# Down-projection pieces of a seven-product FFN: four buffers, earlier loads, residual in parts, differences on GpSimd

## The chip, the cores and the metric

One core of a Trainium2 chip runs the whole program in one launch. The metric is device time in microseconds of that core; lower is better. Five engines work side by side and meet at semaphores: TensorE (PE), VectorE (DVE), ScalarE (ACT), GpSimd (POOL), and SyncE (SP), which here only waits and issues DMAs.

## The reference

Two transformer-like blocks run in turn over 1024 tokens of width 1024, in float32. The change touches the feed-forward part of the second block alone, and the end of what stands before it:

```
x = x + (gate_a * y_a + gate_b * y_b) @ w_out[i]
h = rmsnorm_2(x, g_ffn[i])
x = x + jnp.square(jax.nn.relu(h @ w_ffn_up[i])) @ w_ffn_down[i]     # 1024 -> 4096 -> 1024
ple_gate = jax.nn.sigmoid(rmsnorm_2(x, g_ple[i]) @ w_ple_gate[i])
x = x + ple_gate * (p[i] @ w_ple_proj[i])
return rmsnorm_2(x, g_final)
```

## The kernel before

**Arithmetic.** Each float32 operand is split into a part `hi` that TensorE takes exactly (ACT copies it) and a rest `lo` (DVE subtracts), and a product is three matmuls of 128x512: hi·hi, hi·lo, lo·hi. Both FFN matmuls are done by a scheme of seven products of halves in place of eight, so sums and differences of weight blocks and of activations are formed first. In the code the products are numbered n = 0 to 6.

**Up projection.** 16 column pairs q (0 to 15). Pair 0 is done plainly: L3555 to L3557 run over k = 0 to 7 for four tiles, and k = 0 needs the `lo` of parts 0 and 3 of the activations `xu`, k = 1 those of parts 1 and 6 (EARLY is three quarters of the depth, LATE the last). These EARLY parts are written by `mix2_vector` (L3398 to L3403): four steps of `xu.add` that make sums (each waits for a matmul group of the projection before), then `plain_lo` for parts 0, 1, 6, 3. Pairs 1 to 15 go by seven products of 12 matmuls each (L884 to L887), in the order of `up_order`: (1,0) (1,1) (1,2) (1,3) (1,4) (2,0) (1,5) (1,6) (2,1) ..., the last ones being (14,4) (15,0) (14,5) (14,6) (15,1) to (15,6). Every engine's program walks the same list. In it
- ACT copies products 0, 2, 4 to `kept` (L3643) and makes the `hi` of the next pair's weights;
- DVE adds `kept` to a bank (`f_sum`, product 1, 4, 6) or scales the bank (product 5), makes the `lo` of the next pair's weights, at n = 3 makes the weight sums of the pair after that (`add_all`: four 128x512 operations), and three places later squares the positive part (`f_end`, L193). TensorE waits before product 6 for `f_sum` of product 4;
- GpSimd multiplies products 1, 4, 6 by `rs` (one 128x512 operation each);
- four differences of the seven activations of a pair, `f_differences`, are made by DVE, two at a time, and those of pair 0 at places 4 and 5 of the list, after `f_sum`;
- SP stores the seven results of a pair to DRAM (`store`, 0.25 MB each).

**Down projection.** 28 pieces i, four for each of seven products in the order n = 0, 3, 2, 6, 4, 1, 5. A piece has weights `w` (1 MB), moving activations `x` (1 MB, read back from the stores), and where the weights are a sum or difference (pieces 4 to 19) a second weight block (1 MB) in one of three `w_second` buffers. ACT makes `hi` of both, DVE first the sum in `w_second`, then `lo` of `w` and of `x`. TensorE does 48 matmuls a piece. The sums of pieces 4 to 7 and the differences of 8 to 11 are also stored (`keep`, 1 MB) and read again by later pieces. `w`, `x` have three buffers. All loads and stores are issued by SP, in the order of its program, on one queue. After the last store has landed, its loop is, for i = 0, 1, ...: wait for TensorE's end of piece i; `second_free(i + 3)`; load piece i + 3; at i = 0 load the residual h (4 MB) into `hT2`; `keep(i + 2)`. `second_free(j)` waits, from the fourth sum on, until the `w_second` buffer of three sums earlier has been read by DVE and, where that piece is one of 4 to 11, its `keep` has landed:

```
before = self.sums.index(i) - len(self.second) if i in self.sums else -1
if before >= 0:
    j = self.sums[before]
    q.wait_ge(*self.V.of(self.name, "w lo", j))
    if j in self.saved:
        q.wait_ge(*self.stores[self.saved.index(j) % 2].of(self.name, "kept", self.saved.index(j)))
```

At the first pieces: weights 0 are loaded after product (13,6), moving 0 at list place (15,1) behind that place's store (L3505), weights 1, moving 1 and piece 2 after the list (L3508 to L3513), then six stores of pair 15, then the loop. After the last piece of a product DVE adds the bank to `hT2`.

Of the kernel before, what the change touches and what calls it, by code (L numbers as in the profile page):

```python
# [10 lines left out]
ALU = mybir.AluOpType  # L11
# [3 lines left out]
P = 128  # L15
L = 1024
# [181 lines left out]
class Memory:  # L198
# [51 lines left out]
    def lay_out(self):  # L250
# [133 lines left out]
        self.x_spare = [at(o, "spare", [P, n, HALF]) for o, n in ((66, 3), (87, 1))]  # L384
        self.w_sets = self.weights_at(((87, 91), (20, 28), (0, 4)))
        self.x_sets = self.weights_at(((36, 32), (12, 24), (16, 8)))
        self.w_second = [at(40 + 4 * i, "w_second", [P, 2048]) for i in range(3)]
# [3 lines left out]
        self.rs_b = at(60, "rs", [P, L])  # L391
        self.pT, self.w_proj = (at(40 + 4 * i, n, [P, 2, L]) for i, n in enumerate(("pT", "w_proj")))
        self.ple_tmp = [at(s, "ple_tmp", [P, HALF]) for s in (48, 49, 50, 51)]
        self.w_ple = self.weights((78, 52, 86, 32))
        self.rows_out = [[at(4 * n + 2 * q, "rows_out", [P, HALF]) for q in range(2)] for n in range(SJ)]
# [169 lines left out]
class Sets:  # L565
# [33 lines left out]
    def load_weights(self, q, i):  # L599
        n, g = self.pieces[i]  # L600
        parts = self.WEIGHTS[n]
        for dst, part in zip((self.flat(self.w[0], i), self.other(i) if len(parts) > 1 else None), parts[0::2]):
            if isinstance(part, str):
                q.wait_ge(*self.kept(part, g))
                src = self.stored(part, g)
            else:
                src, dst = self.source(part, g), dst.rearrange("p (j c) -> p j c", c=HALF)
            q.dma_start(dst, src).then_inc(*self.loaded[i % 3].up(self.name, i, by=16))

    def load_moving(self, q, i):  # L610
        n, g = self.pieces[i]
        q.dma_start(self.flat(self.x[0], i).rearrange("p (j t) -> p j t", t=HALF),
                    self.moving(n, g)).then_inc(*self.loaded[i % 3].up(self.name, i, by=16))

# [22 lines left out]
    def landed(self, e, i):  # L637
        e.wait_ge(*self.loaded[i % 3].of(self.name, i))

# [72 lines left out]
def build(nc, a, out):  # L712
# [2640 lines left out]
    def mix2_vector(v):  # L3353
# [43 lines left out]
        landed(v, d_h2)  # L3397
        for step in range(4):  # L3398
            v.wait_ge(*T.of("op", (1, 1, 3, 5)[step]))
            xu.add(v, 0, step, EARLY, spare=mem.x_spare[0])  # L3400
        v.wait_ge(*xu.summed(0))
        for n in (0, 1, 6, 3):
            xu.plain_lo(v, 0, n, EARLY)  # L3403
        yield from residual(6)
# [39 lines left out]
    def down_weights(part, g):  # L3444
        row, col = part
        return a["w_ffn_down_2"][0][g * 8 * P:(g + 1) * 8 * P, col * 512:col * 512 + 512].rearrange(
            "(j r p) c -> r p j c", r=2, p=P)[row]

    dn = Sets("down2", [(4 * g, 4) for g in range(UP_PAIRS // 4)], down_weights,
              lambda what, g: ws_dram[0 if what == "sum" else 1, g],  # L3450
              lambda n, g: f_dram[n, g * 4 * P:(g + 1) * 4 * P, :].rearrange("(j p) t -> p j t", p=P),
              (mem.w_sets, mem.x_sets, mem.w_second), d_seven[1:] + d_seven[:1], d_moving, S2.T, S2.V, S2.A, S2.V)
    LAST = len(dn.pieces) - 1
# [12 lines left out]
    def ffn2_sync(q):  # L3466
        T, V = S2.T, S2.V

        def store(q_, m):
            n, e = F_STORED[m]  # L3470
            m_all = 7 * q_ + m
            q.wait_ge(*(V.of("f", q_, m if m < 3 else m + 1)))
# [6 lines left out]
        wu.load(q, 2, up_block(2))  # L3479
        for k, (u, n) in enumerate(up_order):  # L3480
            if k >= 4:
                before = up_order[k - 4]
# [18 lines left out]
            if (u, n) == (LAST_UP, 1):  # L3501
                q.wait_ge(*T.of("up2", u, 0))
                for m in range(7 * (LAST_UP - 1) - NG, 7 * (LAST_UP - 1)):
                    q.wait_ge(*f_landed(m))
                dn.load_moving(q, 0)  # L3505
            yield
        q.wait_ge(*T.of("up2", LAST_UP, 2))
        dn.load_weights(q, 1)  # L3508
        q.wait_ge(*T.of("up2", LAST_UP, 4))
        dn.load_moving(q, 1)  # L3510
        q.wait_ge(*T.of("up2", LAST_UP, 6))
# [165 lines left out]
    def ffn2_vector(v):  # L3677
# [36 lines left out]

        def f_differences(q, steps):

            for step in steps:
                v.wait_ge(*V.of("f", q, 3 if step == 0 else 3 + step))
                if step == 0:
                    f_free(q, 4)  # L3720
                if step == 2:
                    f_free(q, 5)
                if step == 3:
                    v.wait_ge(*f_landed(7 * q))
                out, x, y = ((4, 1, 3), (3, 3, 0), (5, 1, 3), (0, 2, 5))[step]
                tt(v, f_tile(q, out), f_tile(q, x), f_tile(q, y), ALU.subtract).then_inc(*V.up("f", q, 4 + step))

        def less_lo(part, js):
# [21 lines left out]
        for k, (q, n) in enumerate(up_order):  # L3750
# [20 lines left out]
            if k in (4, 5):  # L3771
                f_differences(0, (2 * k - 8, 2 * k - 7))
            if k >= 3:
                f_end(*up_order[k - 3])
            for late in (4, 5):
                if k >= late and up_order[k - late][1] == 6:
                    f_differences(up_order[k - late][0], (2 * late - 8, 2 * late - 7))
            if (q, n) == (LAST_UP, 4):
# [3 lines left out]
        for n in (4, 5, 6):  # L3782
            f_end(LAST_UP, n)
        f_differences(LAST_UP, range(4))
        for i in range(LAST + 1):
# [7 lines left out]
            if set_end(i):  # L3793
                if n == 0:
                    v.wait_ge(*d_h2b[1].total())
                for p in range(4):
# [17 lines left out]
    def ffn2_gpsimd(g):  # L3814
        V, A, G = S2.V, S2.A, S2.G
        for k, (q, n) in enumerate(up_order):
            if n in (1, 4, 6):
                e = F_PIECES[n]
# [372 lines left out]
```

## Time and profile before

| | us |
|---|---|
| median of 3 runs | 2908.89 (2907.97 to 2910.61) |
| profiled execution | 2907.16 |
| its span | 2905.3 |
| TensorE busy | 2764.3 (95%) |
| DVE busy | 1605.2 (55%) |
| ACT busy | 864.9 (30%) |
| GpSimd busy | 356.4 (12%) |
| DMA bytes | 341.76 MB, mean 118 GB/s |

The span is the profiled execution without what lies around it (1.9 us). Busy shares are means over stages of different kinds; in the touched stages, from 2100 us to 2760 us of the span, they differ much from the means, so the rows below are taken by stage. An engine's busy time holds time in which an instruction has begun and is held up.

### The profile page before, as it was taken

To read this page: it belongs to the slowest core of one execution; us is meant where nothing else is said; L and a number is where in the kernel's file an instruction comes from. 1 tells how busy PE (TensorE), PEld (TensorE's weight loads), DVE (VectorE), ACT (ScalarE), POOL (GpSimd) and SP (SyncE) were. 2 spreads that over 40 slices of the span, in tenths; PEclk is the share of its full clock that TensorE was granted. 3 is DMA by queue.
4 is the path that set the end of the run, shared out by engine and by line. 5 is a ranking of instruction groups with operands and counts; after the bars stand their busy time and mean duration, and the time that the engine had idled before them with its cause. 6 is when DMAs were issued, how large, how long until landed. Compare 5 with 4: busy or idle time off the path is not lost.

```text
span 2905.3 us, 37488 instructions
## 1 busy us (share of the span) xinstructions
PE 2764.3 (95%) x15516; PEld 2236.9 (77%) x15516; DVE 1605.2 (55%) x2076; ACT 864.9 (30%) x1154; POOL 356.4 (12%) x326
## 2 busy tenths in 40 slices
PE   6889999999999999999989899989999998899998
PEld 5677878888888888887778667668878887788876
DVE  6996433232323354535644576655389885576464
ACT  4143312111111141114444443242342322233422
POOL 2000101000000101000000701203112221000021
PEclk9899999999999999999999999989999999999999
DMA  4051011111111112334556323425234445996411
GB/s 182 19 135 66 29 59 45 57 44 46 57 44 48 55 36 106 132 131 131 154 168 184 106 59 118 146 91 185 73 109 160 156 149 200 372 336 241 160 59 58
DMA packets 268312, 341.76 MB, mean 118 GB/s; under 512 B 63120, under 2 KB 177680, under 8 KB 265200
## 3 DMA queue, kind: packets, MB, share of 16 engines
q1 hardware_dynamic: 268144, 339.36, 34.9%
q8 instruction: 124, 2.03, 0.3%
q14 instruction: 44, 0.36, 0.0%
HBM read 241.41 MB, written 98.14 MB: 117 GB/s over the span
## 4 chain that ended last, share of the span: by engine, by line
PE 81%; DVE 9%; DMA 3%; ACT 3%; issue 2%; SPq 1%; POOL 1%; DVEq 0%; ACTq 0%; POOLq 0%
PE bank L858 14%; PE bank L860 14%; PE bank L859 14%; PE bank L3595 3%; PE bank L3597 3%; PE bank L3596 3%; PE bank L884 3%; PE bank L885 3%; PE bank L887 3%; PE bank L2086 2%; PE bank L2789 2%; PE bank L2087 2%; PE bank L2088 2%; DMA w_raw<-f_scratch 1%; DVE w_lo L183 1%
## 5 line engine op out<-in xcount | busy, mean ns | idle before, releaser
L858 PE MATMUL bank<-op_hi,w_hi 128*128 128x512 f32 x1312 | 513.3, 391 | 1.6 <-DVE gates L919 1.5
L859 PE MATMUL bank<-op_lo,w_hi 128*128 128x512 f32 x1312 | 511.5, 390 | 0.0
L860 PE MATMUL bank<-op_hi,w_lo 128*128 128x512 f32 x1312 | 511.5, 390 | 0.0
L183 DVE TENSOR_TENSOR w_lo<-w_raw,w_hi 128x2048 fp32r<-128x2048 f32 (+3 forms) x127 | 271.9, 2150 | 204.9 <-ACT w_hi L455 142.1
L858 PEld LDWEIGHTS bank<-op_hi,w_hi 128*128 128x128 f32 x1312 | 247.0, 188 | 53.4 <-issue 2.2
L860 PEld LDWEIGHTS bank<-op_hi,w_lo 128*128 128x128 f32 x1312 | 246.9, 188 | 51.7
L859 PEld LDWEIGHTS bank<-op_lo,w_hi 128*128 128x128 f32 x1312 | 247.0, 188 | 51.4 <-issue 0.2
L455 ACT ACTIVATE w_hi<-w_raw 128x2048 fp32r<-128x2048 f32 (+2 forms) x83 | 141.4, 1710 | 217.4 <-DMA w_raw<-in_w_in 100.2
L183 DVE TENSOR_TENSOR hT<-hT,bank 128x512 f32<-128x512 f32 x156 | 102.3, 684 | 167.6 <-PE bank L860 157.0
L3595 PE MATMUL bank<-w_hi,w_hi 128*128 128x512 f32 x448 | 176.6, 394 | 13.9 <-DVE w_lo L183 13.9
L183 POOL TENSOR_TENSOR sq_sum<-sq_sum,sq 128x1024 f32<-128x1024 f32 (+1 forms) x34 | 72.6, 2135 | 872.2 <-ACT sq L695 870.6
L3596 PE MATMUL bank<-w_lo,w_hi 128*128 128x512 f32 x448 | 175.6, 392 | 0.0
L3597 PE MATMUL bank<-w_hi,w_lo 128*128 128x512 f32 x448 | 175.5, 392 | 0.0
L884 PE MATMUL bank<-hi,hi 128*128 128x512 f32 x420 | 165.1, 393 | 4.7 <-ACT kept L3643 3.4
L183 POOL TENSOR_TENSOR f_lo<-h_tmp,f_hi 128x512 fp32r<-128x512 f32 x44 | 65.7, 1514 | 616.3 <-ACT f_hi L1753 616.3
L858 PE MATMUL bank<-f_hi,w_hi 128*128 128x512 f32 x352 | 137.6, 391 | 3.2 <-POOL f_lo L183 3.2
L860 PE MATMUL bank<-f_hi,w_lo 128*128 128x512 f32 x352 | 137.7, 391 | 0.0
L859 PE MATMUL bank<-f_lo,w_hi 128*128 128x512 f32 x352 | 137.6, 391 | 0.0
L183 DVE TENSOR_TENSOR h_tmp<-bank,rs 128x512 f32<-128x512 f32 x44 | 30.2, 686 | 171.2 <-PE bank L860 157.4
L3595 PEld LDWEIGHTS bank<-w_hi,w_hi 128*128 128x128 f32 x448 | 85.0, 190 | 34.2 <-DVE w_lo L183 16.7
L2086 PE MATMUL bank<-op_hi,w_hi 128*128 128x512 f32 x256 | 105.8, 413 | 1.7 <-DVE w_lo L183 1.7
L183 DVE TENSOR_TENSOR gates<-bank,rs 128x512 f32<-128x512 f32 x46 | 31.2, 691 | 133.9 <-PE bank L860 133.9
(516 smaller groups left out, 5408.4 us busy)
## 6 DMA issues: line engine op xcount, KB each, us to landing
f_scratch<-f_out SPq DMA_DIRECT2D x112, 256.0 KB, 2.0
w_raw<-f_scratch SPq DMA_DIRECT2D x28, 1024.0 KB, 9.6
w_raw<-in_w_ffn_down SPq DMA_DIRECT2D x24, 1024.0 KB, 5.4
record<-record_scratch SPq DMA_DIRECT2D x16, 1024.0 KB, 5.2
block<-in_w_ffn_up SPq DMA_DIRECT2D x16, 1024.0 KB, 5.4
w_raw<-in_w_in SPq DMA_DIRECT2D x13, 1024.0 KB, 5.8
w_second<-in_w_ffn_down SPq DMA_DIRECT2D x12, 1024.0 KB, 9.5
w_raw<-in_w_gate SPq DMA_DIRECT2D x11, 1024.0 KB, 5.1
```

Of the source, the lines that this page charges most:

```text
L183: return e.tensor_tensor(out, x, y, op)
L455: s.activation(self.flat(self.hi, i), self.flat(self.raw, i), ACT.Copy).then_inc(*self.hi_done.up(i))
L858: t.matmul(ps[:], hi[:, k, wc], x[0][:, k, xc], start=n == 0, stop=False)
L859: t.matmul(ps[:], hi[:, k, wc], x[1][:, (k + turn) % KD, xc], start=False, stop=False)
L860: last = t.matmul(ps[:], lo[:, k, wc], x[0][:, k, xc], start=False, stop=n == kt - 1)
L884: t.matmul(ps[:], w.hi(q, n)[:, j, :], x.hi(i, n)[:, j, :], start=start, stop=False, skip_group_check=more)
L885: t.matmul(ps[:], w.hi(q, n)[:, j, :], x.part(i, n, lo=1)[:, j, :], start=False, stop=False, skip_group_check=more)
L887: last = t.matmul(ps[:], w.part(q, n, lo=1)[:, j, :], x.hi(i, n)[:, j, :], start=False, stop=end, skip_group_check=more)
L2086: t.matmul(ps[:], hi[:, k, :], op[0][:, k, hs(half)], start=k == 0, stop=False)
L3595: t.matmul(ps[:], w[0][:, j, wc], x[0][:, j, :], start=start, stop=False, skip_group_check=more)
L3596: t.matmul(ps[:], w[0][:, j, wc], x[1][:, j, :], start=False, stop=False, skip_group_check=more)
L3597: last = t.matmul(ps[:], w[1][:, j, wc], x[0][:, j, :], start=False, stop=stop, skip_group_check=more)
```

## The change

- The weights and moving activations of the down pieces get a fourth buffer; `w_second` keeps three. `RINGS = 4` replaces 3 in SP's loop: at i it now waits for the end of piece i, `second_free(i + 4)`, and loads piece i + 4. Piece 3 is loaded right after the last store has landed.
- Moving 0, weights 1 and moving 1 are loaded inside the list, at (14,5), (15,4), (15,6), ahead of the stores of those places.
- The residual is loaded in four parts of 1 MB, at i = 0, 2, 6, 13.
- `f_differences` moves from DVE to GpSimd: pair 0 at place 4, pair q - 1 at (q,3), pair 15 after the list, each before GpSimd's own multiplication of that place.
- In `mix2_vector` the `lo` of parts 0, 3, 6 is made ahead of the fourth sum, that of part 1 after it.
- The buffers of the gate weights, `pT` and `w_proj` of the part that follows move, and the gate weights are loaded one at i = 23, two at i = 24, in place of two at i = 22.

```diff
-        self.w_sets = self.weights_at(((87, 91), (20, 28), (0, 4)))
-        self.x_sets = self.weights_at(((36, 32), (12, 24), (16, 8)))
+        self.w_sets = self.weights_at(((87, 91), (20, 28), (0, 4), (52, 56)))
+        self.x_sets = self.weights_at(((36, 32), (12, 24), (16, 8), (78, 82)))
...
-        self.pT, self.w_proj = (at(40 + 4 * i, n, [P, 2, L]) for i, n in enumerate(("pT", "w_proj")))
+        self.pT, self.w_proj = (at(78 + 4 * i, n, [P, 2, L]) for i, n in enumerate(("pT", "w_proj")))
...
-        self.w_ple = self.weights((78, 52, 86, 32))
+        self.w_ple = self.weights_at(((40, 44), (87, 91), (32, 36), (52, 56)))
...
         for step in range(4):
+            if step == 3:
+                v.wait_ge(*xu.summed(0, 0, 2))
+                for n in (0, 3, 6):
+                    xu.plain_lo(v, 0, n, EARLY)
             v.wait_ge(*T.of("op", (1, 1, 3, 5)[step]))
             xu.add(v, 0, step, EARLY, spare=mem.x_spare[0])
         v.wait_ge(*xu.summed(0))
-        for n in (0, 1, 6, 3):
-            xu.plain_lo(v, 0, n, EARLY)
+        xu.plain_lo(v, 0, 1, EARLY)
...
+    RINGS, BACK, BACK_FOR = 4, (0, 2, 6, 13), (0, 3, 2, 5)
...
         for k, (u, n) in enumerate(up_order):
+            if (u, n) == (LAST_UP - 1, 5):
+                q.wait_ge(*T.of("up2", LAST_UP, 0))
+                dn.load_moving(q, 0)
+            if (u, n) == (LAST_UP, 4):
+                q.wait_ge(*T.of("up2", LAST_UP, 2))
+                dn.load_weights(q, 1)
+            if (u, n) == (LAST_UP, 6):
+                q.wait_ge(*T.of("up2", LAST_UP, 4))
+                dn.load_moving(q, 1)
...
+        for i in range(3, RINGS):
+            dn.load_weights(q, i)
+            dn.load_moving(q, i)
         for i in range(LAST + 1):
-            if i + 3 <= LAST:
+            if i + RINGS <= LAST:
                 q.wait_ge(*T.of("down2", i))
-                dn.second_free(q, i + 3)
-                dn.load_weights(q, i + 3)
-                dn.load_moving(q, i + 3)
-            if i == 0:
-                q.dma_start(hT2[:], h2_dram.rearrange("(k p) t -> p k t", p=P)).then_inc(*d_h2b[1].up(by=16))
-            if 0 <= i + 2 <= LAST:
+                dn.second_free(q, i + RINGS)
+                dn.load_weights(q, i + RINGS)
+                dn.load_moving(q, i + RINGS)
+            if i in BACK:
+                k = BACK.index(i)
+                if k:
+                    q.wait_ge(*d_h2b[1].of("back", k - 1))
+                col, half = AT[BACK_FOR[k]]
+                q.dma_start(hT2[:, 4 * col:4 * col + 4, hs(half)], h2_dram[4 * col * P:4 * (col + 1) * P, hs(half)].rearrange(
+                    "(k p) t -> p k t", p=P)).then_inc(*d_h2b[1].up("back", k, by=16))
+            if i + 2 <= LAST:
                 dn.keep(q, i + 2)
-            if i == LAST - 5:
-                wt_p.load(q, 2)
+            if i == LAST - 4:
+                wt_p.load(q, 1)
+            if i == LAST - 3:
+                q.wait_ge(*T.of("down2", i))
+                wt_p.load(q, 3)
...
+        def f_differences(q):
+            for step in range(4):
+                g.wait_ge(*(V.of("f", q, 3) if step == 0 else G.of("f", q, 3 + step)))
...
+                out, x, y = ((4, 1, 3), (3, 3, 0), (5, 1, 3), (0, 2, 5))[step]
+                tt(g, f_tile(q, out), f_tile(q, x), f_tile(q, y), ALU.subtract).then_inc(*G.up("f", q, 4 + step))
         for k, (q, n) in enumerate(up_order):
+            if k == 4:
+                f_differences(0)
+            if n == 3 and q > 1:
+                f_differences(q - 1)
...
+        f_differences(LAST_UP)
```

## Rows read from the trace of the kernel before

**Rows 1.** Stretch: length, PE, PEld, DVE, ACT, POOL busy (instructions), PEclk, DMA share, GB/s.

```profile
2200.00:2300.00 100.00, 100.00 (x443) 82.81 (x442) 88.47 (x125) 29.57 (x52) 25.67 (x16) 1.00 0.45 159
2400.00:2500.00 100.00, 83.53 (x338) 67.55 (x337) 54.59 (x48) 27.21 (x22) 7.95 (x5) 0.90 0.69 263
2480.00:2490.00 10.00, 7.14 (x32) 5.58 (x30) 2.41 (x2) 2.13 (x2) 0.00 (x0) 1.00 1.05 409
```

**Rows 2.** Timeline of PE: start, duration, instruction, [idle before <- releaser].

```profile
2113.38 0.47 PE L3555 MATMUL bank<-hi,hi 128*128 128x512 f32 x1 [3.30 <-DVE block_lo L183]
...
2162.11 0.50 PE L884 MATMUL bank<-hi,hi 128*128 128x512 f32 x1 [1.35 <-DVE f_out L183]
...
2426.89 0.80 PE L884 MATMUL bank<-hi,hi 128*128 128x512 f32 x1 [3.37 <-ACT kept L3643]
...
2452.09 0.77 PE L3595 MATMUL bank<-w_hi,w_hi 128*128 128x512 f32 x1 [5.76 <-DVE w_lo L183]
...
2494.47 0.76 PE L3595 MATMUL bank<-w_hi,w_hi 128*128 128x512 f32 x1 [7.34 <-DVE w_lo L183]
```

**Rows 3.** The same view right after two idle times of PE.

```profile
2112.00:2116.00 4.00, 2.62 (x12) 2.19 (x13) 3.62 (x5) 1.49 (x2) 0.00 (x0) 1.00 0.21 80
2426.00:2428.00 2.00, 1.10 (x3) 0.92 (x4) 1.03 (x2) 0.84 (x2) 0.26 (x1) 0.50 0.00 0
```

**Rows 4.** Timeline of DVE before the plain product.

```profile
2104.68 1.76 DVE L183 TENSOR_TENSOR sum<-block,sum 128x1536 f32<-128x1536 f32 x1 [2.20 <-PE bank L860]
2106.47 6.76 DVE L183 TENSOR_TENSOR block_lo<-block,hi 128x1536 fp32r<-128x1536 f32 x4
```

**Rows 5.** Timeline of POOL at 2150 and 2437 us.

```profile
2150.40 1.67 POOL L183 TENSOR_TENSOR f_out<-f_out,rs 128x512 f32<-128x512 f32 x1 [27.71 <-ACT rs L924]
...
2437.68 1.29 POOL L183 TENSOR_TENSOR f_out<-f_out,rs 128x512 f32<-128x512 f32 x1 [8.28 <-DVE f_out L183]
```

**Rows 6.** Timeline of DVE in the same stretch, and at 2286 us.

```profile
2150.82 0.69 DVE L183 TENSOR_TENSOR f_out<-bank,rs 128x512 f32<-128x512 f32 x1
2151.54 1.08 DVE L193 SCALAR_TENSOR_TENSOR f_out<-f_out 128x512 f32<-128x512 f32 x1
...
2158.59 0.68 DVE L183 TENSOR_TENSOR sum<-block 128x512 f32<-128x512 f32 x1
...
2161.37 0.68 DVE L183 TENSOR_TENSOR f_out<-bank,kept 128x512 f32<-128x512 f32 x1
...
2286.06 0.69 DVE L183 TENSOR_TENSOR block_lo<-block,hi 128x512 fp32r<-128x512 f32 x1 [2.23 <-ACT hi L555]
```

**Rows 7.** Timeline of DVE at the start of the down projection.

```profile
2453.78 2.87 DVE L183 TENSOR_TENSOR f_out<-f_out,f_out 128x512 f32<-128x512 f32 x4
...
2485.48 2.29 DVE L183 TENSOR_TENSOR w_second<-w_raw,w_second 128x2048 f32<-128x2048 f32 x1 [11.08 <-DMA w_raw<-f_scratch]
```

**Rows 8.** Timeline of ACT before the last up products.

```profile
2422.65 1.91 ACT L647 ACTIVATE w_hi<-w_raw 128x2048 fp32r<-128x2048 f32 x1 [3.92 <-DMA w_raw<-f_scratch]
```

**Rows 9.** Timeline of SP's issues.

```profile
2416.24 0.37 SPq L612 DMA_DIRECT2D w_raw<-f_scratch  x1
...
2458.88 0.38 SPq L608 DMA_DIRECT2D w_raw<-in_w_ffn_down  x1
...
2507.12 0.37 SPq L608 DMA_DIRECT2D w_raw<-in_w_ffn_down  x1
...
2508.70 0.73 SPq L622 DMA_DIRECT2D w_sums_scratch<-w_second  x1
...
2617.84 0.37 SPq L608 DMA_DIRECT2D w_raw<-in_w_ffn_down  x1
```

**Rows 10.** DMA issues of 2500 to 2510 us, with KB each and us to landing.

```profile
w_raw<-in_w_ffn_down SPq DMA_DIRECT2D x1, 1024.0 KB, 5.2
...
w_raw<-f_scratch SPq DMA_DIRECT2D x1, 1024.0 KB, 10.6
w_sums_scratch<-w_second SPq DMA_DIRECT2D x1, 1024.0 KB, 12.6
```

More of the change, by code:

```diff
@@ L607, in load_weights @@
                 src, dst = self.source(part, g), dst.rearrange("p (j c) -> p j c", c=HALF)
-            q.dma_start(dst, src).then_inc(*self.loaded[i % 3].up(self.name, i, by=16))
+            q.dma_start(dst, src).then_inc(*self.loaded[i % len(self.loaded)].up(self.name, i, by=16))
     def load_moving(self, q, i):
@@ L612, in load_moving @@
         q.dma_start(self.flat(self.x[0], i).rearrange("p (j t) -> p j t", t=HALF),
-                    self.moving(n, g)).then_inc(*self.loaded[i % 3].up(self.name, i, by=16))
+                    self.moving(n, g)).then_inc(*self.loaded[i % len(self.loaded)].up(self.name, i, by=16))
     def keep(self, q, i):
@@ L637, in landed @@
     def landed(self, e, i):
-        e.wait_ge(*self.loaded[i % 3].of(self.name, i))
+        e.wait_ge(*self.loaded[i % len(self.loaded)].of(self.name, i))
     def raw(self, i):
@@ L3451, in build @@
               lambda n, g: f_dram[n, g * 4 * P:(g + 1) * 4 * P, :].rearrange("(j p) t -> p j t", p=P),
-              (mem.w_sets, mem.x_sets, mem.w_second), d_seven[1:] + d_seven[:1], d_moving, S2.T, S2.V, S2.A, S2.V)
+              (mem.w_sets, mem.x_sets, mem.w_second), d_seven[1:] + d_seven[:1] + [d_xb], d_moving, S2.T, S2.V, S2.A, S2.V)
     LAST = len(dn.pieces) - 1
@@ L3471, in store @@
             m_all = 7 * q_ + m
-            q.wait_ge(*(V.of("f", q_, m if m < 3 else m + 1)))
+            q.wait_ge(*(V.of("f", q_, m) if m < 3 else S2.G.of("f", q_, m + 1)))
             if m_all >= NG:
@@ L3500, in ffn2_sync @@
                 wu.load(q, 3, up_block(3))
[L3501 to L3505, printed above, removed]
             yield
[L3507 to L3510, printed above, removed]
         q.wait_ge(*T.of("up2", LAST_UP, 6))
@@ L3713, in f_plain @@
             stt(v, x, x, 0.0, x, ALU.max, ALU.mult).then_inc(*V.up("f", 0, e))
[L3715 to L3726, printed above, removed]
         def less_lo(part, js):
@@ L3770, in ffn2_vector @@
                 wu.add_all(v, q + 2)
-            if k in (4, 5):
-                f_differences(0, (2 * k - 8, 2 * k - 7))
             if k >= 3:
                 f_end(*up_order[k - 3])
-            for late in (4, 5):
-                if k >= late and up_order[k - late][1] == 6:
-                    f_differences(up_order[k - late][0], (2 * late - 8, 2 * late - 7))
             if (q, n) == (LAST_UP, 4):
@@ L3783, in ffn2_vector @@
             f_end(LAST_UP, n)
-        f_differences(LAST_UP, range(4))
         for i in range(LAST + 1):
@@ L3793, in ffn2_vector @@
             if set_end(i):
-                if n == 0:
-                    v.wait_ge(*d_h2b[1].total())
+                if n in BACK_FOR:
+                    v.wait_ge(*d_h2b[1].of("back", BACK_FOR.index(n)))
                 for p in range(4):
@@ L3815, in ffn2_gpsimd @@
         V, A, G = S2.V, S2.A, S2.G
+        def f_differences(q):
+            for step in range(4):
+                g.wait_ge(*(V.of("f", q, 3) if step == 0 else G.of("f", q, 3 + step)))
+                if step == 0 and q > 1:
+                    g.wait_ge(*f_landed(7 * (q - 2) + F_BEFORE[4]))
+                if step == 2 and q > 1:
+                    g.wait_ge(*f_landed(7 * (q - 2) + F_BEFORE[5]))
+                if step == 3:
+                    g.wait_ge(*f_landed(7 * q))
+                out, x, y = ((4, 1, 3), (3, 3, 0), (5, 1, 3), (0, 2, 5))[step]
+                tt(g, f_tile(q, out), f_tile(q, x), f_tile(q, y), ALU.subtract).then_inc(*G.up("f", q, 4 + step))
         for k, (q, n) in enumerate(up_order):
+            if k == 4:
+                f_differences(0)
+            if n == 3 and q > 1:
+                f_differences(q - 1)
             if n in (1, 4, 6):
```

## The prediction

> **What bounds the kernel now.** I read busy time by stretch first, then the timeline of each engine where TensorE falls short. In the up projection TensorE is never idle for long: 443 matmuls of 128x512 in 100 us, all at full clock, 0.2257 us each, while DVE is 88% busy there [rows 1]. A product of 12 matmuls is 2.71 us, a pair of seven 19.0 us, a down piece of 48 is 10.84 us. From 2400 to 2500 us there are only 338 matmuls, so 105 x 0.2257 = 23.7 us are lost. The timeline of PE names 3.37 + 5.76 + 7.34 = 16.5 us of it as idle time ahead of product (15,5), piece 1 and piece 4; the other 7.2 us, 2.4 per stall, are matmuls at the lower of the two clock levels [rows 2]: after the idle 3.37 us the granted clock was 0.50 (1.2 GHz), after another of 3.30 us at 2113 us it stayed 1.00 (2.4 GHz) [rows 3]. Two more stalls lie before, 3.30 us ahead of the plain product and 1.35 us ahead of product (1,6) at 2162.11 [rows 2]. So 21 us of idle time and 7 us of clock are all that the touched stages can give back.
>
> **1. Parts 0, 3, 6 ahead of the fourth sum.** TensorE came to the plain product at 2113.38 - 3.30 = 2110.1 and waited for part 3, the last of four `lo` [rows 2]. DVE had idled 2.20 us before the fourth sum and then made four `lo` in 6.76 us, 1.66 each [rows 4]. Begun at 2102.5, parts 0, 3, 6 are done by 2107.5, the sum by 2109.2, part 1 by 2110.9. k = 0 needs only 0 and 3, and its 12 matmuls run until 2112.8, so part 1 is in time. All of the stall goes; next in line is the LATE part, which DVE brings 2.2 us earlier while TensorE needs it six steps of 2.71 us later. **-3.3 us.**
>
> **2. Differences by GpSimd.** Does GpSimd cost DVE anything? At 2150.40 a GpSimd multiplication began and took 1.67 us, until 2152.07; at 2437.68, with DVE idle, the same took 1.29 [rows 5]. Beside it DVE's `f_out<-bank,rs`, with one input in PSUM, took its usual 0.69 us; the next one, both inputs in SBUF, ended only at 2152.6 in place of 2152.2, held until GpSimd was done [rows 6]. So I read: each holds the other off for its whole operation, and a DVE operation that meets one at its worst loses 1.2 us.
>
> The Trainium skill (SBUF — State Buffer, "Who interferes with whom") says that a DVE instruction with two SBUF inputs and a GpSimd one that reads SBUF exclude each other, and that the one which issued second is fully blocked. These rows agree. Its sentence "Issue order, not op shape, decides who blocks" would allow DVE to keep the port, its next instruction being queued; the rows show GpSimd getting in between two DVE operations. By the first reading item 3 costs 4.7 us, by the second nothing.
>
> In a steady pair DVE loses at most 4 x 1.2 = 4.8 us and saves its four differences. These took 2.87 us in a row [rows 7]. The net, up to 1.9 us, falls into an idle time of 2.2 us a pair, where DVE waits for ACT [rows 6], and `f_sum` reads PSUM and isn't held. **0 us**; if DVE fell behind by 0.3 us a pair, 14 pairs would give +4, which I keep for the range.
>
> **3. The one place without cover.** Pair 0's differences go out at place 4, as soon as pair 0's fourth activation is done at about 2158.1. On DVE the four sums of `add_all` follow right then, 2158.59 to 2161.37, and behind them `f_sum` of (1,4), for which TensorE waits before (1,6) [rows 2, 6]. Before, these differences came after `f_sum`. Four GpSimd operations alternate with four sums: 4 x 1.18 = 4.7 us later. Bounds: 0 (DVE keeps the port) and 4 x 1.29 = 5.2. I take 4.7: the operations have equal sizes and kinds as those of the rows. The stall grows to 6 us, and as after 5.76 us the clock will have fallen: +2.3 as above (0 to 2.4). **+7.0 us.** DVE has fewer operations behind it, so (2,6) is in time.
>
> **4. Start of the down projection** (times on the old axis, items 1 and 3 shift them alike). Product (15,4) ended at 2426.89 - 3.37 = 2423.5. TensorE waited since ACT's copy of it stood behind the split of piece 0, whose moving part was issued at 2416.24 and let ACT start only at 2422.65 [rows 8, 9]. Now it is issued behind product (15,0) and the store of pair 14's first result, at about 2410.5, lands by 2417, and ACT splits piece 0 from 2418.7 to 2422.5. The copy is in time: (15,5) starts at 2424.3, (15,6) at 2427.0, done 2429.7. DVE has `f_sum`, `f_end`, one wait of 1.3 us for GpSimd and twice 2.2 us of `lo` to do from 2424.3: piece 0 starts at 2431.4, ends 2442.3. Piece 1's moving part is issued behind three stores at 2427.5, lands 2433.5, is split by 2440: no stall. Piece 2 follows at 2453.2, piece 3 is due at 2464.1.
>
> **5. Last store.** `f_end` of the last products stands behind piece 1's split and ends at 2441.8. Four differences on GpSimd, 1.29 each, alternate with piece 2's `lo` (2.2 each, twice): 9.7 us, where DVE took 2.87 after 2453.78 [rows 7]. Last store issued 2451.5, landed 2.2 us later; SP's loads start at 2453.8, before at 2458.88 [rows 9]. Two loads from an idle queue end 7.9 us after (5.2 for the first [rows 10], then 2.6 each: 1.049 MB at the 409 GB/s of 2480 to 2490 us [rows 1]). From landing to the first matmul piece 4 took 2494.47 - 2485.48 = 9.0 us, 2.3 of it the sum [rows 2, 7]. Piece 3 can start at 2453.8 + 7.9 + 6.6 = 2468.3, **4.2 us late**, ends 2479.1.
>
> **6. Fourth buffer, three `w_second`.** Here is the term that decides. At i SP now needs `second_free(i + 4)`: `keep(i + 1)` landed. That store was issued in turn i - 1 behind piece i + 3's three loads. DMAs of the one queue land in order: of four begun at 2507.12 the third load landed at 2508.08 + 10.6 = 2518.7, the `keep` issued at 2508.70 at 2521.3 [rows 9, 10]. So a turn can't be shorter than loads and `keep` together from an empty queue: 14.2 us by that case, 5.2 + 3 x 2.6 = 13.0 as the least. A piece on TensorE is 10.84. Before, `second_free(i + 3)` asked for `keep(i)`, a turn older, and the queue was never empty.
> When does it begin? Until `keep(4)` 14 MB are queued without a gap (2 for piece 3, 3 each for 4, 5, 6, two parts of the residual, itself): 2453.8 + 5.2 + 13 x 2.56 = 2492.3, while piece 3 ends at 2479.1. Turn 3 starts there, turns 4 to 10 each 13.8 later, one with 2.6 for a residual part: turn 10 at 2591.5. Piece 14's load lands 10.5 later, it starts 9.0 after that, at 2611.0, ends 2621.9. Before, piece 14 ended at 2617.84 (SP's load of that turn waits for it) [rows 9]. With up to 2.7 us of lowered clock in the last piece, +1 taken: **+5.0 us** from 2400 to here, in place of the 20 us that the removed stalls promise. With 13.0 a turn it is -1, with 14.2 +8. Pieces 4 to 6 run without a stall; from piece 7 or 8 on each waits some 3 us. Behind piece 14 no `keep` is left and all is as before.
>
> The Trainium skill (SBUF — State Buffer, "Summary: rules for kernel authors") would have HBM loads reckoned at about 358 GB/s. This trace shows 409 over ten microseconds. At 358, 2.9 us a MB, `keep(4)` would land 5 us later and the sum would be about +12 more.
>
> **7. The rest.** Residual parts are needed at the ends of pieces 7, 11 and 27, all loaded 30 us and more ahead: 0. The gate weights come with 30 us in hand: 0; without that cover a load of 1 MB costs its 5.2 us [rows 10].
>
> **Sum.** -3.3 + 0 + 7.0 + 5.0 = +8.7 us on 2907.2 of the profiled execution: 2915.9. That execution lies 1.7 us under the median, so 2917.5.
>
> **Rivals.**
> A. *The keep isn't in the way* (faster). If a `keep` landed beside the loads, or turns were 11 us, pieces would follow without a gap from 2468.3: piece 14 ends 2468.3 + 12 x 10.84 = 2598.4, -19.4 us; with items 1 and 3 -15.7: 2893. For it: DMA was busy to 1.05 and a fourth buffer is what hides latency; against: the order of landing [rows 10]. 20%.
> B. *DVE keeps the port at pair 0.* Item 3 falls away: +1.7 us, 2910.6. For it: DVE's next instruction is always queued. Against: [rows 5, 6]. 15%.
> C. *Both.* -22.7: 2886. 5%.
> D. *Steady pairs fall behind too, or turns are longer* (slower): +4 and +3 more, 2925. It decides once DVE's loss passes the 2.2 us of idle time, or where a `keep` of 8 KB rows slows the loads. 12%.
> Forecast 48%.
>
> **Numbers.** No change is what lies within 0.2%, 2903.1 to 2914.7. Faster: A and C, 25%. Same: B and the low end of the forecast (turns of 13.0), 20%. Slower: 55%. The range reaches from A to D, 2892 to 2926; the forecast's own is 2911 to 2922.
>
> **What would show it.** Right: no idle time of PE at the plain product; about 6 us before (1,6), four GpSimd differences interleaved with the sums before it; (15,5) reached without a stall; SP waiting for the `keep` in turns 3 to 10, its turns 13 to 14 us apart; PE idle some 3 us before each of pieces 8 to 14. Wrong: turns of 10.9 us, or a sum and a difference side by side at full speed.

## The result, and the profile after

The changed kernel took 2920.98 us (median of 5 runs, 2917.53 to 2924.27), the kernel before 2907.97 beside it (2907.14 to 2910.61): a ratio of 1.0047, 95% interval 1.0035 to 1.0058. By the medians it is 13.0 us slower, by the ratio 13.7, clearly more than no change. The profiled execution has a span of 2918.8 us against 2905.3.

The windows of the changed kernel, with the columns of [rows 1]:

```profile
2200.00:2300.00 100.00, 100.00 (x443) 82.86 (x442) 88.38 (x100) 29.94 (x53) 60.75 (x39) 1.00 0.45 157
...
2400.00:2500.00 100.00, 92.24 (x395) 75.26 (x394) 62.15 (x43) 32.25 (x25) 32.01 (x18) 0.97 0.71 259
2500.00:2600.00 100.00, 85.10 (x351) 68.56 (x350) 47.78 (x25) 22.32 (x12) 0.00 (x0) 0.93 0.84 296
2600.00:2700.00 100.00, 95.94 (x411) 78.65 (x410) 67.84 (x40) 40.83 (x22) 0.00 (x0) 0.97 0.78 286
```

And two stretches of the kernel before that the rows ahead of the prediction left out:

```profile
2500.00:2600.00 100.00, 99.16 (x435) 80.82 (x434) 66.66 (x39) 30.30 (x18) 0.00 (x0) 1.00 0.93 342
2600.00:2700.00 100.00, 100.00 (x443) 82.81 (x442) 61.09 (x33) 37.09 (x20) 0.00 (x0) 1.00 0.68 250
```

The stretch from 2400 holds 57 matmuls more than before, the next one 84 fewer and the one from 2600 another 32 fewer: 59 fewer in all, 13.3 us at 0.2257 each. What the start of the down projection gained was lost right behind it, where the DMA engines at first moved less (296 GB/s for 342). PE's timeline names the places, as [rows 2] did:

```profile
2161.12 0.79 PE L884 MATMUL bank<-hi,hi 128*128 128x512 f32 x1 [5.29 <-DVE f_out L183]
...
2425.18 0.50 PE L884 MATMUL bank<-hi,hi 128*128 128x512 f32 x1 [0.69 <-ACT kept L3658]
...
2433.25 0.47 PE L3610 MATMUL bank<-w_hi,w_hi 128*128 128x512 f32 x1 [2.33 <-DVE w_lo L183]
...
2470.91 0.77 PE L3610 MATMUL bank<-w_hi,w_hi 128*128 128x512 f32 x1 [4.74 <-DVE w_lo L183]
...
2530.70 0.76 PE L3610 MATMUL bank<-w_hi,w_hi 128*128 128x512 f32 x1 [2.76 <-DVE w_lo L183]
...
2546.27 0.47 PE L3610 MATMUL bank<-w_hi,w_hi 128*128 128x512 f32 x1 [2.89 <-DVE w_lo L183]
...
2578.21 0.77 PE L3610 MATMUL bank<-w_hi,w_hi 128*128 128x512 f32 x1 [8.01 <-DVE w_lo L183]
...
2606.72 0.77 PE L3610 MATMUL bank<-w_hi,w_hi 128*128 128x512 f32 x1 [3.41 <-DVE w_lo L183]
```

There is none at the plain product, where 3.30 us stood. Stalls of 2.8 to 8.0 us stand among pieces 8 to 14. Behind all four some matmuls ran at the lower clock level: behind three from the first matmul on (0.76 or 0.77 us), behind the one at 2546.27 from the seventh on (0.63 us each). Two smaller stalls (1.18 and 0.65 us, pieces 12 and 14) are not shown. The longest is at piece 11, loaded by the turn that came 17.8 us after the one before it, with a residual part between. What SP waited for, from 2400 to 2760 us (total, times, longest), is the clearest single row:

```profile
SPq L631 <- DMA w_sums_scratch<-w_second: 98.9, 8, 13.6
```

L631 is the wait in `second_free` for a `keep`. Before, the same wait came to 4.1 us in all. SP's issues:

```profile
2456.20 0.38 SPq L608 DMA_DIRECT2D w_raw<-in_w_ffn_down  x1
...
2496.03 0.37 SPq L608 DMA_DIRECT2D w_raw<-in_w_ffn_down  x1
...
2510.05 0.33 SPq L608 DMA_DIRECT2D w_raw<-w_sums_scratch  x1
...
2525.61 0.33 SPq L608 DMA_DIRECT2D w_raw<-w_sums_scratch  x1
...
2539.84 0.33 SPq L608 DMA_DIRECT2D w_raw<-w_sums_scratch  x1
...
2557.66 0.33 SPq L608 DMA_DIRECT2D w_raw<-w_sums_scratch  x1
...
2601.68 0.37 SPq L608 DMA_DIRECT2D w_raw<-in_w_ffn_down  x1
```

From turn 3 (2496.03) on they are 14.0, 15.6, 14.2, 17.8 (with a residual part), then 14.1, 14.0, 15.9 us apart, 105.65 in all, where a piece on TensorE is 10.84. The four DMAs of the turn at 2525.61, with KB and us to landing:

```profile
w_raw<-w_sums_scratch SPq DMA_DIRECT2D x1, 1024.0 KB, 4.8
w_second<-in_w_ffn_down SPq DMA_DIRECT2D x1, 1024.0 KB, 7.1
w_raw<-f_scratch SPq DMA_DIRECT2D x1, 1024.0 KB, 10.7
w_sums_scratch<-w_second SPq DMA_DIRECT2D x1, 1024.0 KB, 12.6
```

Counted from their own issue times they landed at 2530.4, 2533.1, 2537.2 and 2539.7, one after the other; SP's next turn began at 2539.84, on the last of them.

### The profile page after: what moved, and what is told of

The parts are those of the page before. It is cut to its first block, busy times and chain, and to the rows that moved or that the text cites. A ratio compares the mean times of both kernels' runs of the same rounds, so it can differ in the third digit from the quotient of the medians.

```text
span 2918.8 us, 37491 instructions
## 1 busy us (share of the span) xinstructions
PE 2769.0 (95%) x15516; PEld 2241.3 (77%) x15516; DVE 1602.9 (55%) x2012; ACT 864.7 (30%) x1154; POOL 461.1 (16%) x390
## 4 chain that ended last, share of the span: by engine, by line
PE 79%; DVE 8%; DMA 5%; ACT 3%; issue 2%; SPq 2%; POOL 1%; DVEq 0%; ACTq 0%; POOLq 0%
PE bank L858 14%; PE bank L860 14%; PE bank L859 14%; DMA w_sums_scratch<-w_second 4%; PE bank L884 3%; PE bank L885 3%; PE bank L887 3%; PE bank L3610 2%; PE bank L3611 2%; PE bank L3612 2%; PE bank L2086 2%; PE bank L2789 2%; PE bank L2088 2%; PE bank L2087 2%; PE bank L3046 1%
## 5 line engine op out<-in xcount | busy, mean ns | idle before, releaser
L183 POOL TENSOR_TENSOR f_out<-f_out,f_out 128x512 f32<-128x512 f32 x64 | 102.4, 1600 | 100.0 <-DVE f_out L193 96.2
```

The costliest lines, as they stand in the source:

```text
L183: return e.tensor_tensor(out, x, y, op)
```

## The experiments

The theory to test: a `keep` lands only behind the three loads queued ahead of it, SP waits for it before it loads again, and so turns take 14 us and more; besides, GpSimd's differences cost DVE 1 us each wherever DVE has no idle time. Rivals: four piece buffers or residual parts are bad in themselves, the amount of data is the limit, or GpSimd costs in every pair. Each kernel was timed in 5 rounds beside the kernel before; ratios are to that.

| kernel | median us | ratio to before | interval |
|---|---|---|---|
| the change | 2920.98 | 1.0047 | 1.0035 to 1.0058 |
| four_second | 2890.66 | 0.9942 | 0.9929 to 0.9954 |
| keep_pool | 2897.96 | 0.9959 | 0.9947 to 0.9972 |
| three_rings | 2898.78 | 0.9969 | 0.9957 to 0.9980 |
| second_whole | 2900.99 | 0.9974 | 0.9963 to 0.9985 |
| dve_diff | 2909.20 | 1.0003 | 0.9995 to 1.0012 |
| reorder_only | 2904.30 | 0.9983 | 0.9974 to 0.9992 |
| second_late0 | 2890.31 | 0.9934 | 0.9922 to 0.9947 |
| second_dve | 2880.61 | 0.9906 | 0.9892 to 0.9919 |
| first_pool | 2887.29 | 0.9923 | 0.9911 to 0.9935 |
| steady_pool | 2882.80 | 0.9909 | 0.9895 to 0.9922 |
| last_pool | 2883.02 | 0.9917 | 0.9903 to 0.9930 |
| early_end | 2883.21 | 0.9913 | 0.9900 to 0.9927 |

**four_second: take what SP waits for away.**

```diff
-        self.w_second = [at(40 + 4 * i, "w_second", [P, 2048]) for i in range(3)]
+        self.w_second = [at(s, "w_second", [P, 2048]) for s in (40, 44, 48, 95)]
```

> The changed kernel with a fourth w_second buffer, nothing else. Theory (the loads wait for a keep that stands behind the loads of the turn before): no such wait is left, turns are 10.9 us, no stall of PE between piece 4 and piece 14; piece 14 ends near 2604 us of the span in place of 2632, so 27 us less than the changed kernel and 12 to 15 us less than the kernel before (ratio about 0.995). Rival (the one queue is simply full: 4 MB a piece at 409 GB/s is 10.3 us, and the residual parts and 14 MB of backlog come on top): at most 5 us less than the changed kernel, PE still idle some us before pieces 8 to 14, ratio about 1.003.

The one line is worth 30 us: 2890.66. SP's wait and the window of this kernel:

```profile
SPq L631 <- DMA w_sums_scratch<-w_second: 25.4, 7, 6.7
```

```profile
2500.00:2600.00 100.00, 100.00 (x443) 82.81 (x442) 70.73 (x38) 35.18 (x20) 0.00 (x0) 1.00 1.01 405
```

PE has no stall between piece 3 and the end of the down projection, and the turns there are 10 to 12 us. The DMAs of a turn still land in order; only the wait is for a `keep` a turn older. So the amount of data was not the limit.

**keep_pool: leave the wait, take the `keep` out of SP's queue.** It is the direct test of why it landed late; three `w_second` as in the change.

```diff
-            if i + 2 <= LAST:
-                dn.keep(q, i + 2)
...
         f_differences(LAST_UP)
+        for i in dn.saved:
+            dn.keep(g, i)
```

> The changed kernel with one edit: the stores of sums and differences (keep) are issued by GpSimd, on GpSimd's own queue, right when DVE has made the sum, and no longer by SP behind the loads of piece i + 4. Three w_second buffers as in the changed kernel, so SP still waits for the keep before it loads. Theory: what made the turns 15 us long is the order of landing in SP's one queue, a keep stood behind three loads. On its own queue it lands before SP asks for it: the wait for w_sums_scratch falls from 98.9 us to under 20, turns are 10.9 to 12 us, no stall of PE from piece 4 to 14 or small ones, span 2889 to 2897. Rival: it is the megabyte itself, or the amount on the 16 engines, that makes turns long: a keep shares the rate with the loads, the wait stays at 60 us or more and the span at 2910 to 2919.

2897.96, span 2893.2, within what the theory gave; the rival had 2910 and more. The wait, in this kernel:

```profile
SPq L631 <- DMA w_sums_scratch<-w_second: 39.2, 6, 9.0
```

The wait shrank from 98.9 to 39.2 us, not under 20: a `keep` on its own queue shares the engines with the loads. In its DMA issues of 2500 to 2520 us it landed after 8.7 us, and SP's loads took up to 19.9:

```profile
w_raw<-f_scratch SPq DMA_DIRECT2D x1, 1024.0 KB, 19.9
w_sums_scratch<-w_second POOLq DMA_DIRECT2D x1, 1024.0 KB, 8.7
```

One stall of 1.55 us is left past piece 3. So it was the place in the queue together with the wait; the rival is right only in that a `keep` beside the loads isn't free.

**three_rings: three piece buffers.** All else as in the change, gate weights loaded as before the change.

```diff
-    RINGS, BACK, BACK_FOR = 4, (0, 2, 6, 13), (0, 3, 2, 5)
+    RINGS, BACK, BACK_FOR = 3, (0, 2, 6, 13), (0, 3, 2, 5)
```

> The changed kernel with three buffers for weights and activations and the turn of before (loads of piece i + 3; the gate weights in their old buffers), all else as changed: early loads, residual in parts, differences on GpSimd. Theory (the fourth buffer brings nothing by itself; what it brought is the wait for the keep of the turn before): turns are 10.9 us, piece 14 ends near 2605 us, about 25 us less than the changed kernel, equal to four_second within 4 us, ratio to before about 0.995. Rival (more pieces ahead is what kills the stalls, so with three buffers the stalls before pieces 4 and 8 of the kernel before come back): 8 to 12 us more than four_second, ratio about 0.999.

The ratio is 0.0078 below that of the change: with three `w_second` the fourth piece buffer by itself costs 22.7 us (0.0078 x 2909). Against four_second it is 0.0027 above, so with four `w_second` the same buffer brings 8 us, with intervals just apart. That is twice the 4 us that the theory allowed, and the low end of the rival's 8 to 12: with three piece buffers two stalls of 1.5 us stand ahead of pieces 4 and 10, which four_second doesn't have. The wait for a `keep` is 3.6 us in all here.

**second_whole: the residual in one piece again.** Based on four_second.

```diff
+            if i == 0:
+                q.dma_start(hT2[:], h2_dram.rearrange("(k p) t -> p k t", p=P)).then_inc(*d_h2b[1].up(by=16))
```

(The four loads in parts and DVE's waits for them go.)

> Four w_second buffers, but the residual loaded as one DMA of 4 MB in turn 0, as before. Theory (DMAs land in order, so 3 MB more stand ahead of piece 5's loads, 7.7 us): piece 5's loads land at 2490 in place of 2482 us and piece 5 is late by some 7 us: 5 to 8 us more than four_second, ratio about 0.9965. Rival (four buffers give the slack for it, since no load is waited for before piece 5): equal to four_second, 0.9942.

0.0032 above four_second, 9 us. Its PE shows where the 4 MB stood in the way, ahead of pieces 3 and 5 (two stalls):

```profile
2470.44 0.77 PE L3605 MATMUL bank<-w_hi,w_hi 128*128 128x512 f32 x1 [4.39 <-DVE w_lo L183]
2498.27 0.47 PE L3605 MATMUL bank<-w_hi,w_hi 128*128 128x512 f32 x1 [3.31 <-DVE w_lo L183]
```

The stall at piece 5 is new (four_second has none there), 3.31 us where some 7 had been expected; seven matmuls at the lower clock came behind it (0.63 us each). At piece 3 the idle time is 2.3 us longer, but the piece begins no later than in four_second, at 2470.44 against 2471.43: TensorE only came to it earlier, and paid with the lower clock behind it. By windows, it did 7 matmuls fewer from 2471 to 2480 us (31 against 38) and 24 fewer from 2480 to 2740 (1125 against 1149): 31 x 0.2257 = 7.0 us of the 9.

**reorder_only: item 1 alone, on the kernel before.**

```diff
+            if step == 3:
+                v.wait_ge(*xu.summed(0, 0, 2))
+                for n in (0, 3, 6):
+                    xu.plain_lo(v, 0, n, EARLY)
...
-        for n in (0, 1, 6, 3):
-            xu.plain_lo(v, 0, n, EARLY)
+        xu.plain_lo(v, 0, 1, EARLY)
```

> The kernel before with only the lo of parts 0, 3, 6 ahead of the fourth sum. Theory: the stall of 3.3 us before the plain product goes and nothing takes its place: 3.4 us less than before, ratio 0.9988. Rival (the LATE part or the activations of pair 0 become late by as much): no change, ratio 1.000.

0.9983, -5 us with an interval from -2.3 to -7.6 (0.9992 and 0.9974 of 2908). The stall at the plain product is gone, the others stand.

**dve_diff: differences on DVE again, all else of the change kept.**

```diff
-            q.wait_ge(*(V.of("f", q_, m) if m < 3 else S2.G.of("f", q_, m + 1)))
+            q.wait_ge(*(V.of("f", q_, m) if m < 3 else (V if (True if q_ == 0 else True if q_ == LAST_UP else True) else S2.G).of("f", q_, m + 1)))
...
+            if k in (4, 5):
+                f_differences(0, (2 * k - 8, 2 * k - 7))
```

(SP then waits for DVE in every case. The other pairs are made on DVE as before the change, and GpSimd's calls go.)

> The changed kernel with all differences of activations on DVE again, at the places of before. Theory (GpSimd and DVE keep each other off, and DVE had room): the four sums before f_sum of (1,4) are 0.7 us apart again, the stall before (1,6) is 1.3 us in place of 5.3 without lowered clock, and the last store goes out some 5 us earlier, all turns with it: 10 us less than the changed kernel, ratio about 1.001. Rival (GpSimd's help matters: DVE at 88% is what spares TensorE): DVE passes f_sum on late in each pair, equal to the changed kernel or slower, ratio 1.005 or more.

1.0003: equal to the kernel before, 12.8 us under the change (1.0047 - 1.0003). PE's stall before (1,6) is 1.35 us again, SP loads piece 3 at 2442.32, not 2456.20, and piece 3 has no stall. But the wait for a `keep` is as long as in the change, and the stalls it makes are still there:

```profile
SPq L631 <- DMA w_sums_scratch<-w_second: 96.0, 8, 13.2
```

**second_dve: both repairs**, the edits of four_second and dve_diff together.

> Four w_second buffers, and all differences on DVE at the places of before. Theory (the two faults of the change are independent and add up; dve_diff was 12 us under the changed kernel, four_second 30): the stall before (1,6) is 1.3 us, piece 3's load goes out 12 to 14 us earlier than in four_second, of which TensorE can use only its lateness before piece 3: 7 to 10 us less than four_second, ratio about 0.991. Rival (what dve_diff gained was only the earlier start of the turns, which no longer matters): 4 us or less under four_second, ratio 0.993.

2880.61, 0.9906: 27 us faster than the kernel before, and the best of all. What GpSimd does costs 10.5 us on this base (0.9942 - 0.9906). Its stalls from the up projection to the end of the down projection:

```profile
2155.89 0.50 PE L884 MATMUL bank<-hi,hi 128*128 128x512 f32 x1 [1.33 <-DVE f_out L183]
2417.99 0.50 PE L884 MATMUL bank<-hi,hi 128*128 128x512 f32 x1 [0.69 <-ACT kept L3658]
2426.28 0.47 PE L3610 MATMUL bank<-w_hi,w_hi 128*128 128x512 f32 x1 [2.56 <-DVE w_lo L183]
```

The next three kernels put one group of differences back on GpSimd, from this base, and so share the 10.5 us out.

**first_pool: pair 0 alone on GpSimd.**

```diff
-            if k in (4, 5):
-                f_differences(0, (2 * k - 8, 2 * k - 7))
...
+            if k == 4:
+                f_differences(0)
```

> The kernel with four w_second buffers and all differences on DVE (2880.61 us), with one edit: the differences of pair 0 alone go to GpSimd, at place 4. Theory (item 3): the four sums of DVE take 1.65 us each in place of 0.68, the stall ahead of product (1,6) grows from 1.3 to 5.3 us and the clock is low for about 4 us after it: +5 to +6 us, 2886. Rival: the two kernels with all differences on GpSimd and with pair 0's moved one place later had equal times, so the stall is given back further on: +2 or less.

0.0017 above the base, 5 us; the intervals overlap, and the trace decides. PE before (1,6), in this kernel:

```profile
2159.81 0.79 PE L884 MATMUL bank<-hi,hi 128*128 128x512 f32 x1 [5.28 <-DVE f_out L183]
```

(1,6) is 3.92 us later than in second_dve (2159.81 against 2155.89), (15,5) 5.80 later (2423.79 against 2417.99): the difference, 1.9 us, is the lower clock.

**steady_pool: pairs 1 to 14 alone on GpSimd.**

```diff
+            if n == 3 and q > 1:
+                f_differences(q - 1)
```

(DVE's calls for these pairs go.)

> The kernel with four w_second buffers and all differences on DVE (2880.61 us), with one edit: the differences of pairs 1 to 14 go to GpSimd, those of pair 0 and 15 stay on DVE. Theory (item 2 of the prediction): nothing, since DVE's idle time of 2 us a pair covers it: 2880.6, within 1.5 us. Rival: what GpSimd takes from DVE in the steady pairs adds up: +4 us or more, half of the 10 us that lie between this kernel and the one with all differences on GpSimd.

0.0003 above the base: nothing that can be told, with 56 of the 64 differences moved.

**last_pool: pair 15 alone on GpSimd.**

```diff
-        f_differences(LAST_UP, range(4))
...
+        f_differences(LAST_UP)
```

(the first on DVE, the second on GpSimd.)

> The kernel with four w_second buffers and all differences on DVE (2880.61 us), with one edit: the differences of pair 15, the last, go to GpSimd. Theory (item 5): the last store is issued some 7 us later and piece 3 starts about 2 us late, as it did with all differences on GpSimd (a stall of 2.08 us): +2 to +4 us, 2883 to 2885. Rival: the fourth buffer and the queue make up for it, 2880.6; or the four DVE splits lose as well and it is +5 or more.

0.0011 above the base, 3 us by the ratios, whose intervals overlap. In this kernel a stall at piece 3 comes back that the base doesn't have:

```profile
2463.68 0.47 PE L3610 MATMUL bank<-w_hi,w_hi 128*128 128x512 f32 x1 [1.89 <-DVE w_lo L183]
```

The three sum to 5 + 1 + 3 = 9 of the 10.5.

**second_late0: pair 0's differences one place later**, on four_second.

```diff
-            if k == 4:
+            if k == 5:
                 f_differences(0)
```

> Four w_second buffers, and the differences of pair 0 on GpSimd one place later, behind its multiplication of (1,4). Theory: in addition to four_second the stall before (1,6) falls from 5.3 to about 1.3 us and the clock stays up: 5 us less than four_second, 17 to 20 us less than before, ratio about 0.9935. Rival (the order at this place doesn't matter, GpSimd's four operations hit DVE a moment later and delay f_sum of (2,4)): equal to four_second.

The mechanism came, the gain did not show: 0.9934 against 0.9942, with intervals that overlap. PE in this kernel:

```profile
2159.41 0.50 PE L884 MATMUL bank<-hi,hi 128*128 128x512 f32 x1 [1.33 <-DVE f_out L183]
...
2430.67 0.77 PE L3610 MATMUL bank<-w_hi,w_hi 128*128 128x512 f32 x1 [3.36 <-DVE w_lo L183]
...
2469.32 0.77 PE L3610 MATMUL bank<-w_hi,w_hi 128*128 128x512 f32 x1 [4.37 <-DVE w_lo L183]
```

The stall before (1,6) is back at 1.3 us, and (15,5) starts 4.3 us earlier than in four_second (2421.57 against 2425.88). At piece 0 next to nothing of it goes: the waits are 3.36 and 3.23 us, and both kernels run matmuls at the lower clock behind them. In four_second the first matmul is still short, but the clock falls three matmuls later:

```profile
2434.84 0.47 PE L3610 MATMUL bank<-w_hi,w_hi 128*128 128x512 f32 x1 [3.23 <-DVE w_lo L183]
...
2435.69 0.63 PE L3610 MATMUL bank<-w_hi,w_hi 128*128 128x512 f32 x1
```

Piece 3 is where it goes. Its load was issued only 2.0 us earlier than in four_second (2454.65 against 2456.60), so that it waited 4.37 in place of 2.08, and 11 matmuls at the lower clock, which four_second doesn't have there, cost another 2.5. At the end of the down projection second_late0 is 0.4 us behind four_second. first_pool, from a base without the late last store, shows the 5 us whole. That they were given back at piece 3 is what these two traces show; it was not tested by itself.

**early_end: `f_end` of the last products and their differences ahead of piece 1's split**, on second_dve.

```diff
-        dn.split_lo(v, 1)
         for n in (4, 5, 6):
             f_end(LAST_UP, n)
         f_differences(LAST_UP, range(4))
+        dn.split_lo(v, 1)
```

> second_dve, and on DVE the last three squares and the last four differences ahead of piece 1's lo in place of behind it. Theory (piece 3 is late only by its load, which waits for the last store): the last store goes out some 4 us earlier, the stall before piece 3, if any is left, goes, and piece 1 is still in time: 0 to 3 us less than second_dve. Rival (piece 1's lo becomes late by the 5 us put ahead of it): 2 to 4 us more than second_dve.

0.9913 against 0.9906, not to be told apart: inconclusive as a size, but the hoped gain isn't there. Nor is the rival's loss: of the 2.4 us by which its span is longer than the base's (2881.4 against 2879.0), 1.7 stand already ahead of (1,6), before the edit can act. Its stall ahead of piece 0 is 2.57 us, as in the base, and the base had no stall behind that which an earlier store could have shortened.

## Why the prediction was right, and where it was not

The forecast, 2917.5 us and slower, was right, and its deciding term, item 6, was the cause: with that term taken out alone the change is faster than before. Where its sizes were off, in its own steps:

**Item 1** right. DVE in the changed kernel, as [rows 4] before:

```profile
2101.15 5.09 DVE L183 TENSOR_TENSOR block_lo<-block,hi 128x1536 fp32r<-128x1536 f32 x3
2106.16 1.75 DVE L183 TENSOR_TENSOR sum<-block,sum 128x1536 f32<-128x1536 f32 x1
2107.95 1.76 DVE L183 TENSOR_TENSOR block_lo<-block,hi 128x1536 fp32r<-128x1536 f32 x1
```

The stages ahead ran 1.36 us earlier in this execution, so that the plain product at 2108.56 is 4.82 - 1.36 = 3.5 us earlier by the edit. The first matmuls behind the old stall had also run 0.1 slower, so that TensorE was 4.93 - 1.36 = 3.57 earlier when it came to (1,6); predicted 3.3.

**Item 2** right: 443 matmuls in 100 us as before, DVE's busy time the same though it has 25 instructions fewer there ([rows 1]: x125, now x100), and steady_pool. What GpSimd took was what DVE saved.

**Item 3** right in kind, +5.9 for +7.0. DVE and GpSimd took turns, as read from [rows 5, 6]. DVE in the changed kernel:

```profile
2153.66 1.78 DVE L183 TENSOR_TENSOR sum<-block 128x512 f32<-128x512 f32 x1
2155.48 1.65 DVE L183 TENSOR_TENSOR block<-block 128x512 f32<-128x512 f32 x1
2157.16 1.63 DVE L183 TENSOR_TENSOR sum<-block 128x512 f32<-128x512 f32 x1
2158.83 1.64 DVE L183 TENSOR_TENSOR sum<-block,sum 128x512 f32<-128x512 f32 x1
2160.39 0.68 DVE L183 TENSOR_TENSOR f_out<-bank,kept 128x512 f32<-128x512 f32 x1
```

And GpSimd:

```profile
2153.22 6.69 POOL L183 TENSOR_TENSOR f_out<-f_out,f_out 128x512 f32<-128x512 f32 x4 [6.08 <-DVE f_out L193]
```

From the first sum to `f_sum` 6.73 us, before 2.78: +3.95, where 4 x 1.18 = 4.7 had been taken. The lower clock added 1.96 to what the matmuls took before: nine of them in 4.0 us after 2161.12 in place of 2.0. Rival B fell with it. The Trainium skill's rule of two SBUF inputs (SBUF — State Buffer, "Who interferes with whom") agrees with these rows; of its sentence on issue order, the reading by which DVE's queued instruction keeps the port does not.

**Items 4 and 5** came about with sizes 1 us short. Item 1, item 3 and the earlier start (which is no effect of the change) shift the forecast's axis by -1.36 - 3.57 + 5.90 = +0.97 us; the last matmul of (15,4) did end 0.97 later than before (2424.49 against 2423.52). So shifted, (15,5) was to start at 2425.3 (it was 2425.18), piece 0 at 2432.4 (2433.25), the load of piece 3 at 2454.8 (2456.20), piece 3 at 2469.3 (2470.91).

**Item 6** is where the sum was short, by 8 us. Turn 3 was to begin at 2492.3 + 1.0 = 2493.3 and began at 2496.03, 2.8 late, 1.4 to 1.6 of it item 5's. The seven turns were to take 7 x 13.8 + 2.6 = 99.2 us and took 105.65: the mis-sized term, +6.5. The one measured case before [rows 10], 14.2 us, was already the right row; I went below it towards 13.0, which assumes 2.6 us for each further megabyte. In the turn shown above the further three took 2.7, 4.1 and 2.5 us: the moving block, read back from the scratch, is the one that took longer, 4.2 in the turn before too. Why it does is open: a block read from a scratch that led its turn landed after 4.8 us, no later than weights do. In the turn before the `keep` took 3.8 us, which made 15.6. Turns without a residual part had a mean of 14.6. Together 9.2 us at turn 10, and piece 14 ended at 2632.41, 14.57 us later than before (2617.84).

One sentence of this item is not so: that the queue was never empty before. Just ahead of its own measured case, the turn at 2507.12, the queue of the kernel before had run dry, and the next turn still didn't wait:

```profile
2505.00:2507.00 2.00, 2.00 (x11) 1.65 (x10) 2.00 (x2) 0.00 (x0) 0.00 (x0) 1.00 0.03 12
```

```profile
2518.00 0.33 SPq L608 DMA_DIRECT2D w_raw<-w_sums_scratch  x1
```

That is 3.3 us before the `keep` of the turn at 2507.12 landed (2521.3). What set the two kernels apart is thus the age of the `keep` that SP waits for, not whether the queue empties.

The ledger of the two profiled executions, to the end of piece 14: -1.36 (the stages ahead) - 3.57 + 5.90 + X = +14.57, so X = 13.60 for items 4 to 6, predicted 5.0. The end of the kernel gave 1.1 back. There TensorE waited 2.07 us for `op_lo` in both; after the change the clock fell behind that wait (seven matmuls of 0.63 us from 2776.50), and the norm that follows was waited for 0.67 us; before, the clock stayed up there, the norm was waited for 2.24 us, and the clock fell behind that (0.63 us each from 2777.90). The short wait, 0.65 to 0.70, stands in just the five experiments in which the clock fell at the first of the two places, whatever their edits, and 2.2 to 2.3 in the other seven: it is no gain of the change. 14.57 - 1.07 = +13.5, the difference of the spans.

The forecast of +8.7 is thus 4.8 short of these 13.5: 8.6 too little in items 4 to 6, less 1.1 too much in item 3, 0.3 too little gain in item 1, and the 2.4 at both ends that the change didn't make. That the total came out nearer than its deciding term is luck: these offsets all ran the other way. The forecast that PE would idle some 3 us before each of pieces 8 to 14 was right for three of them (8, 9, 13): pieces 12 and 14 had about 1, piece 10 nothing, piece 11 had 8.01. **Rival A** (2893) would have been the outcome with a fourth `w_second`: 2890.66. **Rival D** named the right direction, longer turns, and its 2925 lay 4 above. The rate of 358 GB/s, which the prediction cited from the Trainium skill (SBUF — State Buffer, "Summary: rules for kernel authors"), was not the limit: the queue moved 405 GB/s over 100 us of four_second, and the measurement decides.

Not taken out alone were the early loads inside the list, the residual in parts with three `w_second`, and the moved gate weights; what they did is read from the traces only.

## What to carry to other kernels

A deeper ring moves each wait one turn nearer: before adding a buffer, list for every wait in the issuing loop which DMA it is for and how many turns old that is, and deepen all the rings that the loop waits for (four_second), or take the store that it waits for out of the loads' queue (keep_pool). A store that stands behind loads in one queue lands when they have, so a loop that waits for it has the queue's empty-to-empty time as its period. Moving elementwise work to GpSimd cost DVE here as much as it saved, both reading SBUF; it was free where DVE was idle anyway, and the first and last pair of a loop are to be priced by themselves.

## What the hardware showed unexpectedly

- One DVE and one GpSimd operation of 128x512 with SBUF inputs, side by side, take 1.65 us a pair, strictly in turns: DVE's 0.68 becomes 1.65, GpSimd's 1.29 becomes 1.67. Beside DVE's splits of 2.2 us GpSimd's four took 9.24 to 9.45 us.
- Idle times of equal length left different clocks. Behind the wait of 2.07 us for `op_lo` the clock fell in the changed kernel and in five experiments and cost 1.7 us; in the kernel before and in seven it stayed up. Behind 3.30 us at the plain product of the kernel before it stayed up, behind 3.36 us in second_late0 it fell. Some 2 us hang on it, which no edit here aims at.
- The first matmul behind a stall doesn't tell whether the clock falls. Behind 3.23 us in four_second (piece 0) it took 0.47 us, and from the fourth on seven took 0.63; in the changed kernel at 2546.27 the fall came with the seventh. It cost 1.5 to 1.8 us for 40 matmuls there, as where the first one took 0.77 (second_late0, piece 0).
- A megabyte from an idle queue lands after 4.8 to 5.5 us, and in a queue that never runs empty every 2.5 to 2.7; in the turns of four from an idle queue the third, the moving block, takes 3.6 to 4.2 (2.8 in the turn with a residual part).
